# Where scaled activations and their sums stand in VectorE's queue in the first feed-forward, and the order of the last layer norm

**Trace summary.** The page is one execution under the profiler, slowest core; times in us unless marked ns, Lnnn a source line. Parts: engine busy times, 40 slices in busy tenths (PEclk is TensorE's granted clock), DMA queues, the critical chain, the costliest instruction groups (busy, mean ns, idle before and its releaser), DMA issues. The chain is left out here.

```text
span 2059.3 us, 27765 instructions
## 1 busy us (share of the span) xinstructions
PE 2026.6 (98%) x11040; PEld 1732.2 (84%) x11040; DVE 1303.2 (63%) x2057; ACT 1021.1 (50%) x1685; POOL 371.5 (18%) x315
## 2 busy tenths in 40 slices
PE   9999999999899999999999999999999999999997
PEld 6888788888798998888778899898888788899896
DVE  6664656565674755477577575567677577566576
ACT  5664344334452644366357363454566357364363
POOL 0010000000132330255000234130354000323220
PEclk9999999999999999999999999999999999999999
DMA  7332212433223413633332241332533332241331
GB/s 243 97 108 63 82 62 92 134 103 103 82 91 94 144 62 103 161 111 94 117 103 79 86 133 61 114 111 75 164 108 93 106 97 95 67 144 62 123 103 41
DMA packets 201533, 211.58 MB, mean 103 GB/s; under 512 B 7803, under 2 KB 181115, under 8 KB 201404
## 3 DMA queue, kind: packets, MB, share of 16 engines
q1 hardware_dynamic: 194544, 194.13, 30.2%
q0 software_dynamic: 6352, 15.24, 2.8%
q10 hardware_dynamic: 508, 0.43, 0.1%
HBM read 194.55 MB, written 8.95 MB: 99 GB/s over the span
## 5 line engine op out<-in xcount | busy, mean ns | idle before, releaser
L686 PE MATMUL ps<-Phi,wh 128*128 128x512 f32 (+1 forms) x888 | 352.8, 397 | 3.5 <-DVE x_fvv L1359 1.3
L1273 DVE TENSOR_TENSOR wl<-stage,wh 128x1024 fp32r<-128x1024 f32 (+1 forms) x246 | 311.9, 1274 | 61.7 <-ACT wh L2123 42.9
L689 PE MATMUL ps<-Phi,wl 128*128 128x512 f32 (+1 forms) x888 | 332.1, 374 | 0.6 <-DVE wl L1273 0.6
L687 PE MATMUL ps<-Plo,wh 128*128 128x512 f32 (+1 forms) x888 | 331.3, 373 | 0.0
L2123 ACT ACTIVATE wh<-stage 128x1024 fp32r<-128x1024 f32 (+3 forms) x249 | 248.1, 1009 | 61.2 <-PE ps L689 38.6
L686 PE MATMUL ps<-Qhi,wh 128*128 128x512 f32 (+1 forms) x664 | 254.0, 382 | 7.3 <-DVE Qlo L1292 7.3
L687 PE MATMUL ps<-Qlo,wh 128*128 128x512 f32 (+1 forms) x664 | 252.3, 380 | 0.0
L689 PE MATMUL ps<-Qhi,wl 128*128 128x512 f32 (+1 forms) x664 | 252.2, 380 | 0.0
L2748 POOL TENSOR_TENSOR ws<-stage 128x1024 f32<-128x1024 f32 x20 | 55.0, 2748 | 941.5 <-PE ps L689 628.7
L686 PEld LDWEIGHTS ps<-Phi,wh 128*128 128x128 f32 x888 | 167.7, 189 | 41.0 <-issue 11.0
L689 PEld LDWEIGHTS ps<-Phi,wl 128*128 128x128 f32 x888 | 167.1, 188 | 31.8 <-DVE wl L1273 1.0
(11 more groups left out here) (356 smaller groups left out, 4579.8 us busy)
## 6 DMA issues: line engine op xcount, KB each, us to landing
stage<-in_w_ff SPq DMA_DIRECT2D x64, 1024.0 KB, 5.4
stage<-in_w_in SPq DMA_DIRECT2D x39, 1024.0 KB, 5.0
stage<-in_w_up SPq DMA_DIRECT2D x16, 1024.0 KB, 5.5
stage<-in_w_down SPq DMA_DIRECT2D x16, 1024.0 KB, 4.9
stage<-in_w_in SPq DMA_DIRECT2D x30, 512.0 KB, 5.2
stage<-in_w_out SPq DMA_DIRECT2D x12, 1024.0 KB, 4.9
stage<-in_w_bg SPq DMA_DIRECT2D x4, 1024.0 KB, 5.0
vrev<-H SPq DMA_DIRECT2D x2, 2048.0 KB, 14.6
```

What stands on the lines that cost most here:

```text
L686: e.matmul(o, hi[:, k, cs_], hi_x[:, kx, tok], start=k == 0, stop=False)
L687: e.matmul(o, hi[:, k, cs_], lo_x[:, kx, tok], start=False, stop=False)
L689: t = e.matmul(o, lo[:, k, cs_], hi_x[:, kx, tok], start=False, stop=k == nk - 1)
L1273: t = e.tensor_tensor(lo, src, hi.bitcast(F32), ALU.subtract)
```

**Starting point.**

| what | value |
|---|---|
| median of 3 runs | 2061.99 us (2061.61 to 2062.16) |
| the profiled execution | 2061.05 us, its span 2059.3 us |
| TensorE busy | 2026.6 us, 98% of the span |
| VectorE busy | 1303.2 us, 63% |
| ScalarE busy | 1021.1 us, 50% |
| GpSimd busy | 371.5 us, 18% |
| granted TensorE clock, mean | 0.997 of full |

**Task.**

```python
h = h + mixed @ w_out[layer]
n2 = rms_norm(h, norm2_g[layer])
h = h + jnp.square(jax.nn.relu(n2 @ w_up[layer])) @ w_down[layer]
...
ff = jnp.einsum('bsf,fd->bsd', hid, w_ff2)
return layernorm(DEEPNORM_ALPHA * x + ff, ln2_g, ln2_b)     # mean, variance, (x - mu) * rsqrt(var + eps) * g + b
```

**Modification.** In group 0 of the first feed-forward `scaled` and `x_sum` are no longer strewn by steps. A new function `between(j)` issues them inside `ev_up`, on VectorE only, after tile j's eviction (L1630 before) and ahead of its `Qlo`. They are the same twelve instructions: three `xn` at j = 2, three at j = 3, two `xn` and the sum `xs1` at j = 4, `xs3` and `xs2` at j = 5, `xs4` at j = 6.

In the last norm VectorE makes all `times` of half 0 first, then goes through half 1 with `minus(k + 2)` behind `times(k)`, where before all `minus` stood ahead of all `times`. Gain and offset of the tile (6, half 1) move from ScalarE to the end of VectorE's queue (`tensor_scalar`), and the last store waits for that.

```diff
+            def between(j):
+                for k in {2: (0, 1, 2), 3: (3, 4, 5), 4: (6, 7)}.get(j, ()):
+                    scaled(k)
+                for m in {4: (1,), 5: (3, 2), 6: (4,)}.get(j, ()):
+                    x_sum(-2, m)
@@ ev_up, VectorE
                         t.then_inc(*vec_x.up("up", F, i, c))
+                        if g == 0:
+                            between(j)
                     split_low(Qhi[:, j, :], Qlo[:, j, :], fq2[j % 2][:, :], act_x["hidden", F, g, j], ("hidden", F, g, j))
@@ ff, VectorE (and the same spacing, empty, on the other engines)
-                        w.beside.append(spaced(sums, 7) if F else spaced([*(lambda k=k: scaled(k) for k in range(8)), *sums], 3))
+                        w.beside.append(spaced(sums if F else [], 7))
@@ last_three, VectorE
-                    times(0, 5)
+                    times(0, 5, 6, 7)
                     minus(1, 0, 1)
-                    times(0, 6)
-                    minus(1, 2, 3)
-                    times(0, 7)
-                    minus(1, 4, 5, 6, 7)
-                    times(1, *range(8))
+                    for k in range(6):
+                        times(1, k)
+                        minus(1, k + 2)
+                    times(1, 6, 7)
+                    on.wait_ge(vec_norm["times", N, 6, 1])
+                    t = e.tensor_scalar(H[:, 6, HALVES[1]], d8[:, 6, HALVES[1]], prm[:, V_LN2G + 14:V_LN2G + 15],
+                                        prm[:, V_LN2B + 14:V_LN2B + 15], ALU.mult, ALU.add)
+                    t.then_inc(*vec_norm.up("final", N, 6, 1))
@@ last_three, ScalarE
-                    times(1, *range(8))
+                    times(1, 0, 1, 2, 3, 4, 5, 7)
@@ sync
-                on.wait_ge(*(act_norm["final", 3, k, hf] for k in range(k0, k0 + n)))
+                on.wait_ge(*((vec_norm if (k, hf) == (6, 1) else act_norm)["final", 3, k, hf] for k in range(k0, k0 + n)))
```

More of the change, by code:

```diff
@@ L965, in ff @@
                     if g == 0:
-                        w.beside.append(spaced([nothing] * 4, 7) if F else spaced([nothing] * 12, 3))
+                        w.beside.append(spaced([nothing] * 4 if F else [], 7))
                         w.pace = 1.0
```

**Predicted.** TensorE, busy 98% of the span, was taken as the bound, losing time to idles, slow clock and the tail. 2061.05 - 9.0 - 1.08 = 2050.97 for the profiled execution, so a median of 2051.9, range 2050.8 to 2054.8.

**Outcome.** Faster: a run takes 0.52% less time than it did.

The changed kernel takes **2050.92 us** (2050.63 to 2052.22, six runs) against 2061.89 us (2060.66 to 2062.38, six runs) of the kernel before: ratio **0.9948**, 95% interval 0.9935 to 0.9961. It is faster, by 11.0 us of the medians. The forecast was 2051.9 with a range of 2050.8 to 2054.8, so the measurement lies in the range, 0.1 us above its lower end.

A forecast was written before the change was run, and what follows sets the result against it.

The forecast's parts named there:

- The step that found 9.00 us in group 0: First feed-forward's down tiles: 192 matmuls took 52.52 us, 43.52 at full pace; the 9.00 us loss would all come back.
- refill: TensorE, group 0: some 0.45 us of the 9.00 us loss, put down to refilling the pipeline twice after the idles.
- VectorE's queue rebuilt from its spacings: Group 0's up tiles: start-to-start durations put `Qlo` of tile 7 at 527.42 to 528.11, where it ended at 536.56.
- The slack: Group 0: `Qlo` of tile 7 would be ready 1.45 us before TensorE wants it at 529.56.
- The rival of a remainder: Group 0: 0.1 us more per queue instruction leaves TensorE waiting 1.7 us, 2053.7; chance 0.12 shared with a costly tail.
- the instructions stretch: Rival, group 0: moved VectorE instructions slow beside ScalarE; at 2.45 times as long, 2067 us, slower by 5; chance 0.03.
- The slab that had been put behind a weight half ending at 515.4: SyncE's load, issued at 519.07 before: would land by 521.0, 2.1 us ahead of ScalarE's need at 523.1.
- GpSimd's first sum: Released by TensorE, at 545.00 before; would move with it to about 536, its slab landing at 535.1.
- The tail: Last norm: the last store would be issued at 2055.57 and not 2056.65, a gain of 1.08 us, bounds 0 and 1.1.
- The alternation of `times` and `minus`: Rival, last norm half 1: seven waits of 0.12 us cut the tail's gain to 0.2 us, 2052.8; chance 0.12 shared with small remainders.
- the shift from the profiled execution to the median: Profiled execution lay 0.94 us below the runs' median; carried over, it turned 2050.97 into a median of 2051.9.
- The rival in which a part of the wait stays: Group 0: slab 4 us or hidden tile 7 3 us late, clock falling some 2 us: 2057; large remainder, chance 0.05.

The follow-up runs named there:

- the last experiment: Changed kernel with `minus` of tiles (6, half 1) and (7, half 1) made by GpSimd instead of VectorE in the last norm: 2050.65 us, ratio 0.9949 to the kernel before.

**Why the prediction was right.**

**Where the time was.** The step that found 9.00 us in group 0 held to the hundredth: 52.52 us before, 43.52 after. The list of waits alone, 6.6 us, would have given a quarter less. The rest is the lower clock and the 0.45 us that the prediction calls refill. Most of these 0.45 are a matter of how the idle is counted: the profile lets the matmul ahead of an idle last 0.39 us where the pace is 0.23, which hides 0.16 us twice, and the first matmul behind the first idle holds up the next by 0.11.

**VectorE's queue rebuilt from its spacings.** `Qlo` of tile 7 was forecast to start at 527.42 and started at 527.16, of which 0.12 us was there before the queue began. The slack was 1.59 us and not 1.45, and the kernels with two and four more `xn` confirm its size. ScalarE's idle ahead of `f` in the periods j = 3 to 6 fell from 4.14, 3.29, 5.13 and 4.29 us to 2.26, 2.08, 2.86 and 2.35. The rival of a remainder did not come about. (The gain of the period j = 3 in the prediction is 5.53 - 4.35 = 1.18 us and not 1.16, which changes nothing.) Nor did the instructions stretch; that rival needed a doubling, and GpSimd's part in it is real, as the last experiment shows, but GpSimd is idle there.

**SyncE, the weights, GpSimd.** Nothing behind the queue gave the 9 us back. The slab that had been put behind a weight half ending at 515.4 was issued at 515.32. Of TensorE's longest waits after the first quad none grew by more than 0.1 us; at L774 one of 0.7 us that a DMA ended is listed as 0.6 us, ended by VectorE. GpSimd's first sum, which I had put at about 536, began at 535.88:

```profile
535.88 2.40 POOL L2760 TENSOR_TENSOR ws<-stage 128x1024 f32<-128x1024 f32 x1 [383.95 <-PE ps L689]
```

**The tail.** 1.04 us came and not 1.08. ScalarE's end moved by 1.09 us against the last matmuls; the last store, which waits for VectorE too now, was issued 0.07 us behind it where it was 0.02 before. The alternation of `times` and `minus` cost nothing: nineteen steps from the variance on, and the last `times` ends 7.96 us after the last matmuls in both kernels. That rival falls.

**What was off.** For the profiled execution the sum said 2050.97 and 2050.76 came. The 0.2 us are the 0.12 ahead of the down tiles and the 0.14 behind the first quad, less 0.04 of tail. For the median it said 2051.9 and 2050.92 came, which is 1.0 us off. The other 0.8 is the shift from the profiled execution to the median: 0.94 us in the kernel before, carried over as it was, but 0.16 in the changed kernel. That such a shift belongs to the stall and goes with it would fit the clock's cost, 1.94 to 2.77 us in four executions of the old queue, but it is not shown, and the profiled execution of before, with 1.94, was not far from two of the others. So the mechanism and its 9.00 and 1.04 us were right, and that the median still fell inside the range, by 0.1 us, was in part luck.

The rival in which a part of the wait stays had "some 2 us" for the clock. A single idle of 3.24 us cost 2.99. That term was too small, in a case that did not occur.

**What to carry to other kernels.**

When an engine stands between two halves of a job that another engine hands over, put independent work into that wait, not before it and not behind it: the same twelve instructions cost TensorE 9.0 us ahead of the evictions, 8.0 us behind the low halves (576.06 - 524.58 against 43.52), and nothing in the wait. Rebuild the queue with start-to-start spacings and compare with the moment at which the bound engine needs the result. The difference is the room that is left. The loss of a stall is best taken from a count of matmuls at full pace, for the clock adds to the idle.

**What was unexpected.**

The lower clock, with the restart, cost nearly as much as the idle that brought it about: 2.99 us behind one idle of 3.24 us, and 2.97 us behind one of 3.96 us. Behind an idle of 0.95 us the clock stayed full. Among four executions of the same queue its cost reached from 1.94 to 2.77 us.

A `tensor_scalar` from SBUF to SBUF, 128x256, took 0.41 us, hardly less than the `tensor_tensor` beside it with 0.42. Other groups of the changed kernel's trace show what it may pay for (busy us in all, then mean ns of one, between the bars):

```profile
L1499 DVE COPY tm<-b 128x256 f32<-128x256 f32 x4 | 1.1, 286 | 0.0
L1883 DVE TENSOR_SCALAR H<-d,prm 128x256 f32<-128x256 f32 x1 | 0.4, 405 | 0.0
L1968 DVE TENSOR_SCALAR x_z<-x_cs 8x512 f32<-8x512 f32 x2 | 0.8, 416 | 0.1
L1959 DVE TENSOR_SCALAR x_z<-x_z,prm 8x512 f32<-8x512 f32 x2 | 0.9, 475 | 4.4 <-ACT x_z L2632 4.4
```

A copy of this size takes 286 ns, so reading one tensor alone is much faster than the 418 ns of the `tensor_tensor`. But L1959, which reads one scalar per partition from `prm`, takes 59 ns more than L1968, whose scalar is a constant. L1883 reads two such scalars: 286 + 2 x 59 = 404 ns is an estimate from these rows, and 405 was measured. That the scalars are the cause is an inference from these rows; no run changed them alone.
